# Expert entries: the first pair's rows gathered by a slot table ahead of the scatter, the residual's restoring spread

### What does this kernel compute?

```python
def grouped_moe(h, w_router, b_router, w_gate, w_up, w_down):
    logits = h.astype(F32) @ w_router.astype(F32) + b_router.astype(F32)
    probs = jax.nn.softmax(logits, axis=-1)
    grp = probs.reshape(*probs.shape[:-1], N_GROUPS, EXPERTS_PER_GROUP)
    grp_score = lax.top_k(grp, TOPK_EXPERTS)[0].sum(-1)
    g_sel = jnp.argmax(grp_score, axis=-1)
    in_grp = (jnp.arange(N_EXPERTS) // EXPERTS_PER_GROUP) == g_sel[..., None]
    vals, idx = lax.top_k(jnp.where(in_grp, probs, -jnp.inf), TOPK_EXPERTS)
    wts = vals / jnp.sum(vals, -1, keepdims=True)
    gates = jnp.sum(jax.nn.one_hot(idx, N_EXPERTS, dtype=F32) * wts[..., None], axis=-2).astype(h.dtype)
    y = jnp.zeros_like(h)
    for e in range(N_EXPERTS):
        a = jax.nn.silu(h @ w_gate[e]) * (h @ w_up[e])
        y = y + gates[..., e:e + 1] * (a @ w_down[e])
    return y

def block(x, c, l, mixer, ...):
    ...
    x = layer_norm(ALPHA * x + g1 * y, ln1_g[l], ln1_b[l])
    f = grouped_moe(x * (1 + sc2) + sh2, w_router, b_router, w_gate[l], w_up[l], w_down[l])
    x = layer_norm(ALPHA * x + g2 * f, ln2_g[l], ln2_b[l])
```

### Which lines change?

POOL stores the tiles' rows to a DRAM array `hn_d` in token order. When the ranks are there, DVE makes for items 0 and 1 a 0/1 table of which token sits in which row (`FIRST`), PE multiplies it with the token numbers, and POOL gathers the first pair's rows from `hn_d` with two indirect DMAs; the scatters follow, by tile, counted in two groups. SP, PE and ACT start the first pair on `first_in` and `dest_rdy` and take the number of pairs later. In layer 1 the first high and low halves are made ahead of the routing; in layer 0 the first low half comes between `dest_rdy` and `tables`. The gates' weights (`weigh`) and the restoring move between the low halves. Loading the BC rows (`gate_norm`) moves behind the pair loop. One tile of `HN` and some staging tiles have other places, and the constants come in four loads that are waited for together.

```diff
 # SP
-                sp.wait_ge(S("scattered"), 16 * 2 * TILES * (l + 1))
+                sp.wait_ge(S("first_in"), 32 * (l + 1))
                 for j in range(2):
-                    sp.dma_start(HG[j], h_items[:, j, :]).then_inc(S(f"rows_in{j}"), 16)
+                    sp.nop().then_inc(S(f"rows_in{j}"), 16)
                 sp.wait_ge(S("tables"), l + 1)
...
                 def rows_of(j, k):
+                    sp.wait_ge(S("scattered"), 16 * HALF * (l + 1))
+                    sp.wait_ge(S("scattered_rest"), 16 * (2 * TILES - HALF) * (l + 1))
 # PE
-                pe.wait_ge(S("tables"), l + 1)
-                first, last = pairs(pe, l)
+                pe.wait_ge(S("rank_step"), 5 * l + 3)
+                for j in range(2):
+                    for t in range(TILES):
+                        last = pe.matmul(bank[4][:, 2 * j:2 * j + 2], FIRST[:, j, t, :], bf_tok[:, t, :],
+                                         start=t == 0, stop=t == TILES - 1)
+                last.then_inc(S("rank_step"), 1)
+                first = pairs_before(pe, l)
...
+                pe.wait_ge(S("dest_rdy"), l + 1)
                 turn_rows(0, first)
+                pe.wait_ge(S("tables"), l + 1)
+                last = pair_count(pe, l)
 # ACT
+                first = pairs_before(act, l)
+                if l:
+                    high(first, 0)
                 act.wait_ge(S("lg_step"), 2 * l + 1)
                 act.activation(PR, LG, ACT.Exp).then_inc(S("lg_step"), 1)
...
-                for u in range(SPLIT):
+                for u in range(l, SPLIT):
+                    if l == 0 and u == 2:
+                        act.wait_ge(S("next_st"), 16 * NEXT[1])
                     high(first, u)
-                act.wait_ge(S("tables"), l + 1)
-                act.wait_ge(S("x_rdy"), TILES * m)
-                if l:
-                    gate_norm(m)
...
                 with act.Fori(0, last) as k:
                     pair(first + k, False)
+                act.wait_ge(S("x_rdy"), TILES * m)
+                gate_norm(m)
                 pair(first + last, True)
-            act.wait_ge(S("c_in"), 32)
+            act.wait_ge(S("cst_in"), 64)
 # POOL
+                for t in range(TILES):
+                    pool.wait_ge(S("hn"), TILES * m + t + 1)
+                    pool.dma_start(hn_d[cols(t), :], HN[t][0:rows(t), :]).then_inc(S("h_st"), 16)
+                pool.wait_ge(S("h_st"), 16 * (len(LATE) + TILES * (l + 1)))
+                pool.wait_ge(S("rank_step"), 5 * l + 5)
+                for j in range(2):
+                    pool.indirect_dma_start(out=HG[j], out_offset=None, in_=hn_d,
+                                            in_offset=bass.IndirectOffsetOnAxis(ap=tab_i[:, j:j + 1], axis=0))\
+                        .then_inc(S("first_in"), 16)
                 pool.wait_ge(S("dest_rdy"), l + 1)
-                for k in range(2):
-                    for t in range(TILES):
-                        R = rows(t)
+                for t in range(TILES):
+                    R = rows(t)
+                    for k in range(2):
                         pool.indirect_dma_start(out=h_d, ..., in_=HN[t][0:R, :], in_offset=None)\
+                            .then_inc(S("scattered" if t < HALF // 2 else "scattered_rest"), 16)
 # DVE, route
+                STT(flat(VAL), bank[1][:, 0:TILES * NE], 1.0, flat(mb[:, :, :]), ALU.add, ALU.mult)
+                D_()
+                for j in range(2):
+                    last = TT(FIRST[:, j, :, :], VAL[:, :, j:j + 1].to_broadcast([P, TILES, P]),
+                              bf_row[:, :].rearrange("p (o r) -> p o r", o=1).to_broadcast([P, TILES, P]), ALU.is_equal)
+                last.then_inc(S("rank_step"), 1)
...
+                dve.wait_ge(S("rank_step"), 5 * l + 4)
+                dve.tensor_reduce(tabf, bank[4][:, 0:4].rearrange("p (j c) -> p j c", c=2), AX.X, ALU.add)
+                D_()
+                dve.tensor_copy(tab_i[:, :], tabf).then_inc(S("rank_step"), 1)
...
                 last.then_inc(S("dest_rdy"), 1)
+                first_low()
...
                 dve.engine_nop().then_inc(S("tables"), 1)
 # DVE, experts
-                restore(m - 1)
-                if l == 0:
-                    dve.wait_ge(S("next_st"), 16 * NEXT[1])
-                for u in range(SPLIT):
-                    if u == 2:
-                        take_rows(0, first)
-                        dve.wait_ge(S("scattered"), 16 * 2 * TILES * (l + 1))
-                    low_unit(start, u)
+                def first_low():
+                    if l == 0:
+                        low_unit(first, 0)
+                restore(m - 1, 0, 1)
+                if l:
+                    low_unit(first, 0)
+                route(l, first_low)
+                low_unit(first, 1)
+                take_rows(0, first)
+                dve.wait_ge(S("scattered"), 16 * HALF * (l + 1))
+                low_unit(first, 2)
+                weigh()
+                restore(m - 1, 2)
+                dve.wait_ge(S("scattered_rest"), 16 * (2 * TILES - HALF) * (l + 1))
+                low_unit(first, 3)
+                restore(m - 1, 3, NT)
+                last = pair_count(dve, l)
                 with dve.Fori(0, last) as k:
```

More of the change, by code:

```diff
@@ L69 @@
 CST_W = _at
+FIND_W = P + 2 * TILES
 def constants():
     f = np.float32
-    cst = np.zeros((P, CST_W), f)
+    cst = np.zeros((P, CST_W + FIND_W), f)
     def put(name, a):
@@ L136, in constants @@
     put("gneps", np.full((P, 1), GN_EPS, f))
+    cst[:, CST_W:CST_W + P] = i[None, :] + 1
+    cst[:, CST_W + P::2] = i[:, None]
+    cst[:, CST_W + P + 1::2] = (np.arange(TILES) * P)[None, :]
     inv = np.power(f(10000.0), -np.linspace(0.0, 1.0, RDK // 2, dtype=f)).astype(f)
@@ L181, in trunk @@
         x_d = dram("x_d", (TOK, D))
+        hn_d = dram("hn_d", (TOK, D))
         X_AT = -(-nc.sbuf_base // 32) * 32
@@ L197, in trunk @@
         bf_cum = sb("bf_cum", [P, 2, P], BF16)
+        bf_row = sb("bf_row", [P, P], BF16)
+        bf_tok = sb("bf_tok", [P, TILES, 2], BF16)
+        tab_i = sb("tab_i", [P, 2], I32)
         wr = sb("wr", [P, KD, NE])
@@ L386, in trunk @@
         XT = view(15 * D, KD, TOK)
+        FIND = view(20 * D, FIND_W)
         MT = BC[:, 1, 0:2 * KD * (DEC + 1)].rearrange("p (k r) -> p k r", r=DEC + 1)
@@ L392, in trunk @@
         NEXT_MP = [[view(at + i * NB, NB) for i in range(2)] for at in (2 * SPLIT * UW + D, 20 * NB)]
-        NEXT_ST = [view(at, NB, r=DEC + 1) for at in [16 * TOK + i * NB for i in range(7)]
-                   + [24 * TOK + NT * NB + TILES * 2 * NB + 2 * NB] + [10 * NB, 11 * NB, 22 * NB, 23 * NB]]
+        NEXT_ST = [view(at, NB, r=DEC + 1) for at in [4 * D + i * NB for i in range(8)] + [10 * NB, 11 * NB, 22 * NB, 23 * NB]]
         GNB = BC[:, 0, :]
@@ L513, in trunk @@
         assert o <= MWORDS, o
-        HN = [view((2 * SPLIT - 2) * UW + t * D, D) for t in range(TILES)]
+        HN = [view((2 * SPLIT - 2) * UW + t * D, D) for t in range(NT)] + [BC[:, 0, :]]
+        FIRST = over("FIRST", [P, 2, TILES, P], BF16, SC_AT, 0)
+        HALF = 2 * 2
         ro = [2 * SPLIT * UW + 2 * D]
@@ L522, in rview @@
             return view(ro[0] - int(np.prod(shape)), *shape)
-        LG, PR, KEY, EQ, S1, S2, PM, DST = [rview(TILES, NE) for _ in range(8)]
+        LG, PR, KEY, EQ, S1, S2, PM, DST, VAL = [rview(TILES, NE) for _ in range(9)]
         PAIRS = rview(TILES * NG, 6)
@@ L530, in trunk @@
         itf = rview(ITEMS - NE + 2)
+        tabf = rview(2)
         mb = over("mb", [P, TILES, NE], BF16, ATT_AT, 0)
@@ L547, in pairs_before, with pair_count @@
             return first
+        def pair_count(eng, l):
+            return eng.value_load(np_i[0:1, l:l + 1], min_val=NE // 2 - 1, max_val=ITEMS // 2 - 1)
         def pairs(eng, l):
-            return pairs_before(eng, l), eng.value_load(np_i[0:1, l:l + 1], min_val=NE // 2 - 1, max_val=ITEMS // 2 - 1)
+            return pairs_before(eng, l), pair_count(eng, l)
         def raw(s):
@@ L903, in _ @@
                 pe.nop().then_inc(S(f"hg_ps{j}"), 2)
-            pe.wait_ge(S("cst_in"), 16)
+            pe.wait_ge(S("cst_in"), 64)
             pe.wait_ge(S("c_step"), 1)
@@ L1155, in experts @@
                 pe.wait_ge(S("out_ev"), TILES * (m + 1))
-                pe.wait_ge(S("rank_step"), 2 * l + 1)
+                pe.wait_ge(S("rank_step"), 5 * l + 1)
                 for t in range(TILES + 1):
@@ L1382, in turn_decode @@
             def turn_decode():
-                pe.wait_ge(S("s_p"), 1)
+                pe.wait_ge(S("s_nb"), 2)
                 for q in range(NPG):
@@ L1559, in next_block @@
                 split(*unit_after(blk))
-            act.dma_start(CROW[0:DEC, :], A["c_sample"]).then_inc(S("c_in"), 16)
-            act.dma_start(CROW[DEC:DEC + 1, :], A["c_prompt"]).then_inc(S("c_in"), 16)
-            act.dma_start(cst[:, :], A["cst"]).then_inc(S("cst_in"), 16)
```

(79 more changed lines are left out.)

### Where does the old version spend its time?

One profiled execution on the slowest core, in us unless ns is written; L12 is line 12 of the kernel. 1 busy time (PEld: TensorE's weight loads), 2 busy tenths in 40 slices (PEclk: granted clock), 3 DMA queues, 4 the chain that ended last, 5 costly groups with the idle time before them and its releaser, 6 DMA issues.

```text
span 1931.7 us, 22508 instructions
## 1 busy us (share of the span) xinstructions
PE 1618.1 (84%) x7565; PEld 1146.9 (59%) x7565; DVE 1244.2 (64%) x1837; ACT 871.8 (45%) x1028; POOL 100.6 (5%) x149
## 2 busy tenths in 40 slices
PE   4899999899989975999997378998799639999980
PEld 2555457664567534788775166655576538787760
DVE  2441663426544557989984742488856679888868
ACT  1232423234331244788873322332552428888741
POOL 0000100001000001000001100001000020000011
PEclk8999999999999976999998659999789669999995
DMA  8667852228333679999998611113402379999963
GB/s 313 257 223 279 317 202 99 65 88 291 123 110 109 226 252 344 376 393 393 391 392 312 212 59 66 44 44 88 132 23 93 116 253 384 391 393 393 391 231 122
DMA packets 199839, 434.11 MB, mean 225 GB/s; under 512 B 15904, under 2 KB 20016, under 8 KB 198725
## 3 DMA queue, kind: packets, MB, share of 16 engines
q1 hardware_dynamic: 174338, 339.04, 49.0%
q0 software_dynamic: 18384, 73.10, 9.8%
q10 hardware_dynamic: 7036, 20.93, 3.1%
HBM read 378.84 MB, written 66.78 MB: 231 GB/s over the span
## 4 chain that ended last, share of the span: by engine, by line
PE 61%; DVE 13%; DMA 12%; issue 5%; DVEq 4%; ACT 4%; POOL 1%; ACTq 0%; SPq 0%; POOLq 0%
PE bank L712 24%; PE bank L1182 18%; PE bank L696 4%; DMA RING<-in_w_gate 3%; ACT WH L1770 2%; DMA RING<-in_w_up 2%; PE bank L734 2%; PE bank L763 2%; DMA RING<-in_w_mod 2%; DVE WL L2661 1%; PE bank L1107 1%; DMA RING<-in_w_in_ret 1%; DMA RING<-in_w_in_dsa 1%; PE bank L703 1%; DVE RINGR L2163 1%
## 5 line engine op out<-in xcount | busy, mean ns | idle before, releaser
L2661 DVE TENSOR_TENSOR WL<-RING,WH 128x2048 fp32r<-128x2048 f32 x192 | 435.8, 2289 | 63.9 <-ACT WH L1770 62.4
L712 PE MATMUL bank<-RINGR,HTH 128*128 128x512 f32 (+3 forms) x1264 | 411.9, 410 | 9.1 <-DVE RINGR L2163 9.1
L1770 ACT ACTIVATE WH<-RING 128x2048 fp32r<-128x2048 f32 x192 | 364.9, 1916 | 118.9 <-PE bank L1182 101.6
L712 PEld LDWEIGHTS bank<-RINGR,HTH 128*128 128x128 f32 (+1 forms) x1264 | 232.6, 193 | 101.4 <-issue 35.0
L712 PE MATMUL bank<-RINGR,HTL 128*128 128x512 f32 (+3 forms) x632 | 253.6, 402 | 0.0
L2163 DVE TENSOR_TENSOR RINGR<-RING,RINGR 128x2048 fp32r<-128x2048 f32 (+1 forms) x48 | 106.1, 2211 | 190.5 <-PE bank L734 139.7
L696 PE MATMUL bank<-cst,M 128*128 128x128 f32 (+2 forms) x695 | 111.4, 290 | 138.8 <-DMA M<-h_d 54.4
L1182 PE MATMUL bank<-WH,HGH 128*128 128x512 f32 x512 | 204.7, 400 | 4.5 <-DVE HGL L2670 4.5
L1182 PE MATMUL bank<-WL,HGH 128*128 128x512 f32 x512 | 201.7, 394 | 0.0
L1182 PE MATMUL bank<-WH,HGL 128*128 128x512 f32 x512 | 201.6, 394 | 0.0
L696 PEld LDWEIGHTS bank<-cst,M 128*128 128x128 f32 (+2 forms) x695 | 88.4, 155 | 186.6 <-issue 55.9
(11 more groups left out here) (338 smaller groups left out, 2183.4 us busy)
## 6 DMA issues: line engine op xcount, KB each, us to landing
RING<-in_w_gate SPq DMA_DIRECT2D x64, 1024.0 KB, 10.8
RING<-in_w_up SPq DMA_DIRECT2D x64, 1024.0 KB, 11.3
RING<-in_w_down SPq DMA_DIRECT2D x64, 1024.0 KB, 11.5
RING<-in_w_mod SPq DMA_DIRECT2D x48, 1024.0 KB, 10.5
RING<-in_w_in_ret SPq DMA_DIRECT2D x24, 1024.0 KB, 5.2
RING<-in_state_ret SPq DMA_DIRECT2D x16, 1024.0 KB, 7.1
out_ret_sample<-RING POOLq DMA_DIRECT2D x16, 1024.0 KB, 7.1
h_d<-y_d POOLq DMA_DIRECT2D x8, 1536.0 KB, 7.4
```

The lines of the kernel that those rows point to most:

```text
L712: last = pe.matmul(out, x_[:, c, :], w_[:, c, :], start=start and c == n == 0, stop=stop and c == 3 and n == 2)
L1770: act.activation(WH[:, u % SPLIT, :, :], raw(u % RAW), ACT.Copy).then_inc(S("hi_rdy"), 1)
L2661: TT(WL[:, u % SPLIT, :, :], raw(u % RAW), WH[:, u % SPLIT, :, :].bitcast(F32), ALU.subtract)\
```

### What were the times without the change?

| what | value |
|---|---|
| median of 3 runs | 1932.38 us (1931.74 to 1936.41) |
| the profiled execution | 1933.46 us, span 1931.7 us |
| PE busy | 1618.1 us (84%) |
| DVE busy | 1244.2 us (64%) |
| ACT busy | 871.8 us (45%) |
| HBM traffic | 231 GB/s over the span |
| the chain that ended last | PE 61%, DVE 13%, DMA 12%, issue 5% |
| first expert product, layer 0 | 747.80 us |
| first expert product, layer 1 | 1578.54 us |

### What happened to the run time?

About level: a run takes 0.35% more time than it did.

The changed kernel takes 1937.44 us (median of 14 runs, 1933.88 to 1945.86) against 1931.38 us (14 runs, 1928.08 to 1936.41) beside it: ratio 1.0035, 95% interval 1.0024 to 1.0046. It is slower by about a third of a per cent.

The account below looks back on a forecast made before the run. The prediction took the weight stream, 392 GB/s, to pace both expert phases. Gains of 5.5 us in layer 1 and 3 in layer 0, less 1.5 of costs, made 7 us: 1925 us, range 1914 to 1933.

Parts of the forecast that it names:

- What bounds the stage: Both expert phases: the weight stream sets the pace at 392 GB/s from 1640 to 1680 us, while PE, DVE and ACT have gaps.
- First product 15 us sooner: Layer 1's entry: a low half is ready before routing, so the first product, at 1578.54 before, comes 15 us earlier.
- Last scatter near 1573, fifth low half near 1582 instead of 1588, 5.5 us gained in layer 1: Layer 1's entry: the fourth low half waits for the last scatter; of 10.5 us wasted DMA time the stream keeps 5 to 6.
- Two tiles restored behind that scatter, 4.9 us: Layer 1's entry on DVE: restoring two more tiles takes 4.9 us and stands ahead of the fifth low half.
- Layer 0, 3 us gained: Layer 0's entry: 8.0 us wasted, but the last scatter slips to about 747, reopening a 4 to 5 us gap; 3 us gained.
- Rows stored to DRAM, 1 us: While the modulation weights stream: storing the rows to DRAM costs about 1 us.
- Longer wait on constants, 0.5 us: At the kernel's start: the longer wait on constants costs 0.5 us.
- 2 us more of routing, mostly hidden: DVE's routing: takes 2 us more, which mostly hides.
- The way to the other side: Both entries: early loads delay the last scatter another 8 us, DVE falls behind, each loses 4 us; 1940 us; slower had 0.12.

### Why was the prediction wrong?

The forecast was 1925 us, 7 us faster; measured was 1937.44 against 1931.38 us, slower by 0.35% (interval 0.24 to 0.46%). Two causes were tested one at a time. The main one is the order of work on DVE at the entries of the expert stages. The first product came 14 to 15 us sooner, but the fourth low half waited for the last scatter, which in layer 1 took 8.61 us to land and not 2.9 as before, and behind it two tiles were still restored ahead of the fifth low half. With those two tiles restored ahead of that wait, and nothing else changed, the kernel took 1927.40 us against 1929.87 (ratio 0.998, 0.996 to 0.9999), where the changed kernel had 1.0035. The other cause is a move that the forecast did not price: three broadcast loads of 1.5 MB in layer 1 went from the entry of the expert stage to its last pair, where they share a full DMA (383 and 394 GB/s in two stretches of 10 us) with the last weights. That one move, made alone in the kernel before, took it from 1929.87 to 1936.99 us, ratio 1.0041 (1.0024 to 1.0057). Taken back in the changed kernel it left a ratio of 1.0021 (1.0006 to 1.0036), so there it accounts for only part of the loss.

- **What bounds the stage: not settled by the rows it was read from.** The forecast took the weight stream, 392 GB/s, as the pace, because PE, DVE and ACT had gaps. PE was busy 39.07 of those 40 us, and layer 1's chain in the kernel before runs on PE up to 1727.64 us and first waits long for weights at 1742.29 us. What the forecast drew from it did hold: an earlier first product was worth nothing by itself, and where the entry got 6.8 us shorter by restoring earlier, the last weights landed 6.4 us sooner.
- **First product 15 us sooner: right** (15.5 us in layer 1, 13.7 us in layer 0).
- **Last scatter near 1573, fifth low half near 1582 instead of 1588, 5.5 us gained in layer 1: wrong.** This is the step of the sum that failed. The last scatter was issued at 1570.23 us, so 1573 leaves it about the 2.9 us that it took in the kernel before; it took 8.61 us and was awaited until 1578.96. The fifth low half started at 1586.02, against 1585.81 before (the 1588 of the forecast is where that one ends), and the entry, from the routing table `mb` to the end of the first pair's ninth unit, got 1.2 us longer, not 5.5 shorter. The scatter is 8 rows of 4 KB; with the weights of units 6 and later held back until the scatters had landed, it took 3.26 us. So the loads that the early start sets free stretch the scatter that the fourth low half waits for. The Trainium skill, on the page "DMA: Bandwidth & Descriptors", section "Queues, rings and completion order", says that each DMA engine takes turns among the queues that have work, a packet at a time. The 8.61 us beside the weights and the 3.26 us without fit that, but the turns themselves are not seen in these traces.
- **Two tiles restored behind that scatter, 4.9 us: priced, and rightly, but not seen as the thing to lose by.** Restored ahead of the wait, in which DVE stood 5.28 us in layer 1, they made layer 1's stage 4.9 us and layer 0's 4.1 us shorter, and the kernel about 10 us. About 2 us of that in each layer are PE's clock: without the long wait ahead of them the 24 products of the fifth and sixth units took 5.75 us at a granted clock of 1.00, with it 7.70 and 8.03 us at 0.73 and 0.69. The idea of the change can gain, then, if by little more than the noise: the interval ends at 0.9999, and with the broadcast loads early as well the ratio was 0.9993 (0.9981 to 1.0006).
- **Layer 0, 3 us gained: too much.** From the routing table `mb` to the end of the first pair's ninth unit it took 65.25 us (778.29 - 713.04) against 66.38 (776.86 - 710.48), about 1 us. The last scatter came about as forecast, awaited until 748.73 us (747 forecast) in a trace whose `mb` was 2.6 us later.
- **The BC loads (the three broadcast loads): not priced at all.** The move stands in the diff, and the forecast passed over it. Layer 1's pairs were 4.6 us longer with it alone, and 2.6 us shorter when it was taken back in the changed kernel; 1.6 us of the difference between the two are products at a lower granted clock. 1.5 MB at 392 GB/s are 4.0 us, an estimate that lies between. At the entry the loads cost little or nothing: it took 60.56 and 60.76 us with them, 60.38 and 61.77 us without. In layer 0, where the same loads moved from behind the last pair to ahead of it, the pairs are 2.65 us longer (269.22 against 266.57), but the stretch from there to the next layer's first products is 3.2 us shorter (72.31 against 75.48), so that move about pays for itself in the trace; it was not tested by itself.
- **Rows stored to DRAM, 1 us: not shown.** With the five stores held until the last tile was done the time did not move (ratio 1.0037, 1.0018 to 1.0055).
- **Longer wait on constants, 0.5 us: not tested. 2 us more of routing, mostly hidden:** in layer 1, with `mb` written at the same time, the first scatter was issued 1.5 us later and the last 3.6 us later, on the way to the wait that then held the chain.
- **The way to the other side was named**, the early loads delaying the last scatter by 8 us in both layers and DVE falling behind, with 1940 us as its time. The delay came in layer 1 alone, about 6 us beyond the forecast; the entries lost 1.2 us in layer 1 and gained 1 us in layer 0, not 4 us lost in each. That 1940 lies near the measured 1937 is in good part luck, as the broadcast loads were not in it.

What stays open: with the BC loads early again the changed kernel was still 0.21% slower (0.06 to 0.36%), though layer 1's stage then took 328.05 us against 327.87. That remainder lies outside this stage. About 2 us of it show in layer 0's pairs of that one trace; the rest is no larger than the spread of the upstream stages and was not located. A profiled execution is one run: that of the changed kernel was 3.6 us longer than that of before, where the medians differ by 6.

### What carries over to other kernels?

Where a stream of loads sets the pace, price every byte that a change moves in time, not only the waits that it removes: 1.5 MB of loads lengthened the entry, where the DMA had room, by 0.2 us or not at all, and the last pairs by 2.6 to 4.6 us beside the last weights. When a first operation is brought forward, follow the buffers that come free to the next wait: here the early start released loads that slowed the transfer on which the fourth unit depended. Fill a wait with the work that would otherwise stand behind it; moving the restoring of two tiles ahead of one wait was worth 4.9 us in layer 1's stage and 4.1 us in layer 0's.

### What did the runs show of the hardware?

A scatter of 32 KB took 8.61 and 8.78 us to land beside the weight loads, and in layer 1 it took 3.26 us once they were held and 2.9 us in the kernel before. Twelve products of one unit took 3.03 us at a granted clock of 1.00 (2.4 GHz) and 5.48 us at 0.50 (1.2 GHz). The stages ahead of the experts vary by more than most of the effects here: in five kernels with the same code up to layer 0's routing table, it was written between 706.99 and 713.04 us, so a difference at one point of two traces is no evidence until a second run shows it.
